# A transformer block on eight cores: the mixer's first half gets its normalized input amid a step, and its weight casts are spread differently

**Profile.** The page is one execution under the profiler, slowest core; times in us unless marked ns, Lnnn a source line. Parts: engine busy times, 40 slices in busy tenths (PEclk is TensorE's granted clock), DMA queues, the critical chain, the costliest instruction groups (busy, mean ns, idle before and its releaser), DMA issues. The chain is left out here.

```text
span 2467.3 us, 44986 instructions; the slowest of 8 cores (2458.7 to 2467.3 us)
## 1 busy us (share of the span) xinstructions
PE 2098.4 (85%) x13801; PEld 1201.7 (49%) x13801; DVE 980.1 (40%) x2391; ACT 844.6 (34%) x1907; POOL 998.0 (40%) x1502
## 2 busy tenths in 40 slices
PE   3666667888888888888888865889999999999998
PEld 2333333555655666566666542334444444444443
DVE  4445545655555565555555411212121222212121
ACT  3444444444444444444444312213122222222111
POOL 4666534556556555655565533220202020111102
PEclk9777777999999999999999987989999999999999
DMA  6433321111101111111111119940202030202101
GB/s 189 120 129 128 129 71 37 37 54 54 54 21 45 54 54 54 54 46 54 46 35 36 35 52 196 158 116 18 95 9 94 10 103 18 86 31 72 43 27 52
DMA packets 77544, 167.51 MB, mean 68 GB/s; under 512 B 8192, under 2 KB 36352, under 8 KB 77184
## 3 DMA queue, kind: packets, MB, share of 16 engines
q1 hardware_dynamic: 51440, 147.32, 17.6%
q0 software_dynamic: 25872, 17.30, 5.4%
HBM read 148.35 MB, written 33.55 MB: 74 GB/s over the span
## 5 line engine op out<-in xcount | busy, mean ns | idle before, releaser
L1739 PE MATMUL PS<-f_h2T,f_Wfi 128*128 128x512 bf16 x2816 | 616.5, 380 | 1.4 <-ACT f_h2T L1799 1.4
L1739 PEld LDWEIGHTS PS<-f_h2T,f_Wfi 128*128 128x128 bf16 x2816 | 275.0, 98 | 329.2 <-issue 5.4
L284 PE MATMUL PS<-hT,Wi 128*128 128x256 bf16 (+1 forms) x2816 | 359.5, 282 | 22.7 <-DVE cacc L1071 20.7
L284 PE MATMUL PS<-Wi,hT 128*128 128x512 bf16 (+2 forms) x1800 | 333.3, 332 | 33.6 <-ACT hT L739 32.9
L1782 PE MATMUL PS<-f_Wfo,f_actT 128*128 128x512 bf16 x1408 | 311.0, 383 | 15.9 <-DMA f_Wfo<-w_fo 15.9
L284 PEld LDWEIGHTS PS<-hT,Wi 128*128 128x128 bf16 x2816 | 277.3, 101 | 88.4 <-issue 38.8
L1853 DVE TENSOR_TENSOR f_actT<-f_sg,PS 128x512 bf16<-128x512 bf16 x176 | 121.0, 688 | 451.5 <-PE PS L1739 419.0
L1816 ACT ACTIVATE f_sg<-PS 128x512 bf16<-128x512 f32 x176 | 104.3, 596 | 370.2 <-PE PS L1739 370.2
L1782 PEld LDWEIGHTS PS<-f_Wfo,f_actT 128*128 128x128 bf16 x1408 | 138.2, 98 | 187.5 <-issue 24.0
L284 PEld LDWEIGHTS PS<-Wi,hT 128*128 128x128 bf16 x1800 | 146.4, 104 | 169.8 <-issue 93.7
L1434 POOL TENSOR_TENSOR mergedT<-prb 128x256 bf16<-128x256 f32 x128 | 105.3, 823 | 151.9 <-DVE prb L1159 151.9
(11 more groups left out here) (169 smaller groups left out, 3046.5 us busy)
## 6 DMA issues: line engine op xcount, KB each, us to landing
xb<-xp SPq DMA_DIRECT2D x32, 512.0 KB, 5.1
xb<-xm SPq DMA_DIRECT2D x32, 512.0 KB, 4.6
xr<-xm SPq DMA_DIRECT2D x32, 512.0 KB, 4.3
out<-xr SPq DMA_DIRECT2D x32, 512.0 KB, 2.7
f_xh<-out SPq DMA_DIRECT2D x32, 512.0 KB, 5.2
f_xr<-out SPq DMA_DIRECT2D x32, 512.0 KB, 4.0
out<-f_xr SPq DMA_DIRECT2D x32, 512.0 KB, 2.7
f_Wfi<-w_fi POOLq DMA_DIRECT2D x22, 512.0 KB, 24.0
```

What stands on the lines that cost most here:

```text
L284: ins = e.matmul(out_ap, lhsT=l, rhs=r, start=(i == 0), stop=(i == n - 1))
L1739: ins = e.matmul(RING[u % NR], lhsT=l, rhs=r, start=(i == 0), stop=(i == n - 1))
```

**Old kernel.**

| what | us |
|---|---|
| time, median of 3 (lowest, highest) | 2470.18 (2469.17, 2471.88) |
| profiled execution, its own time | 2468.82 |
| its span on the slowest core | 2467.3 |
| TensorE matmul busy | 2098.4 (85%) |
| VectorE, ScalarE, GpSimd busy | 980.1, 844.6, 998.0 |
| TensorE busy in 180 to 240 us | 38.25 of 60.00 |
| TensorE busy in 840 to 900 us | 52.64 of 60.00 |

**Task.**

```python
h = rmsnorm(x, norm_pre_mix[l])
proj = h @ w_in[l]
aq, ak, av, mq, mk, mv, mo, mi, mf, gates = jnp.split(proj, split_points, axis=-1)
# sliding-window attention on rope(aq), rope(ak), av
mqk = jax.nn.silu(causal_depthwise_conv(jnp.concatenate([mq, mk], axis=-1), conv_w[l], conv_b[l]))
# chunked mLSTM: each chunk of 128 tokens adds kw^T v to a running state (C, n, m)
cell = mlstm_chunkwise(mq, mk, mv, mi + b_igate[l], mf + b_fgate[l])
merged = g_attn * (attn_out @ w_attn_branch[l]) + g_mlstm * (mlstm_out @ w_mlstm_branch[l])
x = x + rmsnorm(merged @ w_out[l], norm_post_mix[l])
h2 = rmsnorm(x, norm_pre_ffn[l])
gate, up = jnp.split(h2 @ w_ffn_in[l], 2, axis=-1)
x = x + rmsnorm((jax.nn.silu(gate) * up) @ w_ffn_out[l], norm_post_ffn[l])
```

**Change tried.** In the steps of the first half, the two h of the tile after next are made by VectorE between the parts of the running maximum and the convolution, and no longer at the end of the step. ScalarE evicts both transposed h, and TensorE transposes both, ahead of the first v projection. ScalarE squares both x together, and its decay comes after the second v eviction. Weight casts on GpSimd go from three a step to two, one at the start of a step and one at its end; the last eight are loaded and cast in the first main step, two after each band and each cell scale. The first two x tiles are queued ahead of the constants, and the post-norm gain is loaded later, with a semaphore of its own.

```diff
             for s in range(-2, NP):
-                k = min(left, -(-NL // (NP + 2)))
+                k = min(left - 8, 2)
                 load_at[s] = (NL - left, NL - left + k)
                 left -= k
+            load_at[NP] = (NL - left, NL)
...
# pe_mix
                     if a:
                         turn_h(2 * t)
+                        turn_h(2 * t + 1)
                     if b:
                         proj_tok("MV", 2 * s, C_MV)
                     if 0 <= s + 1:
                         cumsum(s + 1)
                     if a:
-                        turn_h(2 * t + 1)
                         proj_kvg(2 * t)
                         proj_kvg(2 * t + 1)
...
# sp_mix
-                for dst, src in consts:
-                    e.dma_start(out=dst[:], in_=src).then_inc(const_in, 16)
...
                 load_x(0)
                 load_first(0)
                 load_x(1)
+                for dst, src in consts:
+                    e.dma_start(out=dst[:], in_=src).then_inc(const_in, 16)
...
+                e.dma_start(out=gpost[:], in_=gains_d[:, 0, :]).then_inc(gp_in, 16)
+                for s in range(-2, NP):
+                    for j in range(*load_at[s]):
+                        load_later(j)
+                    if 2 * s + 9 <= 2 * NP + 1:
+                        load_x(2 * s + 9)
+                    if 2 * s + 10 <= 2 * NP + 1:
+                        load_x(2 * s + 10)
...
+                    if s == NP:
+                        for j in range(*load_at[s]):
+                            load_later(j)
...
# act_mix
                     if a:
                         evict_h(2 * t)
+                        evict_h(2 * t + 1)
                     if b:
                         evict_mv(2 * s)
                     if nx:
                         square_x(2 * nx)
-                    if a:
-                        evict_h(2 * t + 1)
-                    if s + 1 >= 0:
-                        decay(s + 1)
+                        square_x(2 * nx + 1)
                     if b:
                         evict_mv(2 * s + 1)
...
-                    if nx:
-                        square_x(2 * nx + 1)
+                    if s + 1 >= 0:
+                        decay(s + 1)
...
# dve_mix
                     if b:
                         state(2 * s)
+                    if nx:
+                        head(2 * nx)
                     if s + 1 >= 0:
                         running_max(s + 1)
...
                     if s + 1 >= 0:
                         to_spread(s + 1)
+                    if nx:
+                        head(2 * nx + 1)
...
                     if a:
                         silu(t, 3)
-                    if nx:
-                        head(2 * nx)
-                        head(2 * nx + 1)
...
# pool_mix, first half
+                    j0, j1 = load_at[s]
+                    if j0 < j1:
+                        cast(j0)
                     if b:
                         weigh_v(2 * s)
                     if nx:
                         rstd_x(2 * nx)
+                        rstd_x(2 * nx + 1)
...
-                    for j in range(*load_at[s]):
+                    for j in range(j0 + 1, j1):
                         cast(j)
...
# pool_mix, main steps
                     if b:
                         band(2 * t)
+                    if s == NP:
+                        cast(load_at[s][0])
+                        cast(load_at[s][0] + 1)
                     if o:
                         rstd_o(2 * w + 1)
                     if b:
                         cell_scale(2 * t)
+                    if s == NP:
+                        cast(load_at[s][0] + 2)
+                        cast(load_at[s][0] + 3)
...
```

More of the change, by code:

```diff
@@ L88, in build_program @@
         const_in = sem("const_in")
+        gp_in = sem("gp_in")
         prep_d = sem("prep_dve")
@@ L213, in build_program @@
                       (idb, idb_d), (idf, idf_d), (trif, trif_d), (trib, trib_d), (onesf, onesf_d), (onesb, onesb_d), (sel, sel_d),
-                      (pair, pair_d), (gpost, gains_d[:, 0, :])]
+                      (pair, pair_d)]
             ALL_CONST = 16 * len(consts)
@@ L668, in sp_mix @@
                     load_first(i)
+                load_x(3)
+                load_x(4)
                 load_cs(NP - 1)
                 load_cs(NP)
[L671 to L675, removed]
-                            for j in range(*load_at[s]):
-                                load_later(j)
-                        load_x(2 * s + 9)
[L679 to L689, removed]
+                e.dma_start(out=gpost[:], in_=gains_d[:, 0, :]).then_inc(gp_in, 16)
[3 more added lines that the diff above has]
+                    if 2 * s + 9 <= 2 * NP + 1:
+                        load_x(2 * s + 9)
+                    if 2 * s + 10 <= 2 * NP + 1:
+                        load_x(2 * s + 10)
+                    if s == NP - 3:
+                        load_x(2 * NP + 2)
+                    if s == NP - 2:
+                        load_x(2 * NP + 3)
+                        load_cs(NP + 1)
+                    if s == NP - 1:
+                        load_x(2 * NP + 4)
+                        load_x(2 * NP + 5)
                 for s in range(NP, NT + 2):
@@ L1163, in scale_out @@
                     e.wait_ge(o_rs, m + 1)
+                    if not m:
+                        e.wait_ge(gp_in, 16)
                     if ropes[0]:
@@ L1482, in pool_mix @@
                         add_q(2 * t)
-                    if nx:
-                        rstd_x(2 * nx + 1)
-                    if main:
                         add_q(2 * t + 1)
-                    for j in range(*load_at[s]):
+                    for j in range(j0 + 1, j1):
                         cast(j)
@@ L1539, in pool_mix @@
                         band(2 * t + 1)
+                    if s == NP:
+                        cast(load_at[s][0] + 4)
+                        cast(load_at[s][0] + 5)
                     if c:
@@ L1543, in pool_mix @@
                         cell_scale(2 * t + 1)
+                    if s == NP:
+                        cast(load_at[s][0] + 6)
+                        cast(load_at[s][0] + 7)
                     if c:
```

**Effect.** The edit cost 0.59% of the run time.

The changed kernel takes 2486.84 us (median of five runs) beside 2471.88 us for the kernel before in the same session: a ratio of 1.0059, 95% interval 1.0047 to 1.0071. It is slower by 0.6%, about 15 us, where 2443 us was forecast.

The account below looks back on a forecast made before the run. In the mixer's first half it saw no engine saturated, but a chain hopping between engines, with TensorE's clock at 0.74. Sum: 2470 - 37 (shorter steps) + 10 (late casts) = 2443 us, range 2422 to 2463.

Parts of the forecast that it names:

- TensorE's two waits for h: Mixer's first half: TensorE waits about 4.1 us a step for h, 1.9 for the second transposed h; both come apart.
- the weighed v: First half: a cost without its own size; value eviction and its GpSimd weighing now stand behind two h evictions.
- 2.2 us a step kept, 37 us in all: Mixer's first half: of 6.0 us of waits a step, 2.2 stay gained; over 17 steps 37 us off.
- just ahead of the first convolution: First-half step: the second h on DVE (VectorE) sits there, still on the path; a cost without its own size.
- About 10 us of the late casts on the path: First main step: eight casts, 25 us of GpSimd work, mostly during existing waits; about 10 us lengthens the path.
- The prediction's way through the rotated q and the cell scale: First main step: late casts cost about 10 us by delaying the mask, the cell scale and the rotated q.
- the 3.1 us of another weight: GpSimd casts: one piece costs 3.1 us, so the eight in the first main step are 25 us of work.
- The earlier x: Start of the kernel: gains nothing much, since ScalarE still waits for all constants; no term in the sum.
- The forecast's own way to the other side: Step stays bound by ScalarE and DVE, gaining some 5 us; casts delay first main step 13 us: 2478 us; slower 0.07.

**Why the prediction was wrong.**

The main cause of the measured outcome is a line of the change that the prediction did not weigh: ScalarE's decay (an exponential that scales the running state, 0.19 us of work) went behind the second v eviction, the copy of a tile's second projected v out of PSUM. With that alone put back, the changed kernel went from 1.0059 to 0.9949 of the kernel before (27 us), and its steps of the first half from 20.01 to 18.09 us. The rest of the loss is in the weight casts: with their old places and spread alone put back the kernel took 0.9999, and with the decay put back as well 0.9855, 36 us less again. In the traces the mixer grew by 18.7 us: 7.4 less in 15 steps of the first half, 8.0 more at the start, 12.3 more around the first two main steps and 5.8 more in the later ones.

- **That TensorE's two waits for h would come apart: right for the first, hardly for the second.** The 62.0 us of waiting for h in 15 steps are gone; of the 28.5 us of waiting for the evicted h 22.8 remain. Other waits of TensorE grew: for the weighed v, which the prediction had named among the costs, from 23.9 to 47.3 us, and for the convolution, by 36.5 us (21.9 and 14.6).
- **2.2 us a step kept, 37 us in all: the step that failed.** Measured were 0.5 us a step, 7.4 us over 15 steps. The estimate put the second of a tile's two h "just ahead of the first convolution" as a cost of its own length. It left out what stands ahead of that h on VectorE: an operand that waits for the decay, and a decay that waits in ScalarE's fixed order until TensorE's second v projection is made and evicted. So the decay ran 1.8 us after its input was ready (202.88 beside 201.07), and the convolution started 1.65 us after its own matmuls. With the decay back and the casts as before, a step takes 18.04 us, 2.46 below the kernel before. That is near the 2.2, but partly by luck: the prediction gave no terms that add up to 2.2, and in that kernel too 25.3 us of the wait for the evicted h remain.
- **About 10 us of the late casts on the path: the size was about right in the trace, too large in the time.** The two intervals around the first two main steps grew by 12.3 us; without casts in the first main step they were 11.1 us shorter. By time the casts there are worth 3 us, within the noise, where a cast still opens each step, and 7 us where none does, so a part came back elsewhere. The prediction's way through the rotated q and the cell scale was right too: TensorE's waits for them grew by 10.2 and 2.7 us. One late piece took 2.77 us, not the 3.1 us of another weight that the prediction went by, so eight are 22 us of work and not 25.
- **The start: put at nothing in the sum.** The earlier x was said to gain nothing much. The new order of the first loads started the first transposes 2.9 us sooner, but the cast that now opens a step waited 20.53 us for its DMA in the first one, ahead of the roots of x, and the second step came 8.0 us later than before. With that cast at the end of the step the start took 48.3 us beside 50.1 before the change. In the steps that follow the opening cast cost almost nothing (20.01 to 19.88 us).
- **The forecast's own way to the other side came close**: a step still bound by the chain of ScalarE and VectorE, some 5 us gained in all and 13 us lost to casts, for 2478 us. It had the steps and the casts nearly right (7.4 and 12.3), and lacked the 8.0 us of the start and the 5.8 us of the later main steps. Slower had been given a chance of 0.07.
- **Left open:** the 12 later main steps took 5.8 us more in the trace, with the same instructions in the same order, and stayed 5 to 8 us longer in all the variants, with and without the casts. On core 0 of the two kernels they last 64.7 to 65.1 us where the granted clock is 1.00, 66.2 to 67.3 where it is 0.97 and 67.6 to 68.4 where it is 0.95; of the twelve, four had 1.00 and one 0.95 before, two and three after. What decides which step keeps its clock, the runs do not show.

Two of those steps, from windows of one step each on core 0 (length, busy us by engine, granted clock, DMA share, GB/s), before:

```profile
668.62:733.38 64.76, 56.74 (x494) 39.28 (x493) 37.49 (x99) 29.14 (x77) 39.60 (x66) 1.00 0.14 44
```

and the same step after:

```profile
684.73:750.98 66.25, 57.44 (x487) 40.15 (x493) 37.54 (x99) 29.16 (x77) 39.66 (x66) 0.97 0.14 43
```

**What to carry to other kernels.**

When an operation moves to an earlier place, look at every neighbour that the same diff moves on the other engines: on an engine with a fixed order, a 0.2 us operation inherits the wait of whatever now stands ahead of it, and here that was worth 27 us with the late casts and 36 us without them. An operation that waits for a DMA belongs behind the work of its step that others wait for, above all in the first steps, where its data is not there yet. Before a stall is counted as gained, follow the chain once more through the new order, from the producer that comes last to the consumer.

**What was not expected of the hardware.**

A tile's second h took 1.54 us in every step of the changed kernel in which it ran beside GpSimd's weighing of v (1.07 us, started 0.07 us earlier), 12 times from 100 to 340 us. With the decay and the casts put back it runs ahead of the weighing, and all 24 h in that stretch took 0.74 to 0.75 us. So the late decay cost twice, by the wait and by a VectorE operation that met a GpSimd one. The Trainium skill, page "SBUF — State Buffer", section "SBUF: two separate sides", says that a VectorE operation in a two-port mode, or with two inputs in SBUF beside a GpSimd operation that reads SBUF, shares one pair of ports with GpSimd under an exclusive lock, which whichever starts first keeps for its whole instruction. The trace agrees in the main: the h lost 0.80 us beside a weighing that started first and had about 1.0 us left to run. That this h is in such a mode no run here shows, nor how much of what a step lost comes from the wait and how much from the longer h.

A granted clock that rose from 0.74 to 0.84 in the steps of the first half, with matmul time down from 38.25 to 35.51 us in a window of 60 us, went with a step only 0.5 us shorter: while the chain between the engines set the step, the faster TensorE waited more.
